# Cached keys issued by SyncE between the row stores, cached values later, one value block earlier

**Profile.** How to read it: one execution, slowest core, us unless ns; L and a number is a source line. 1 busy time by engine, 2 the same in 40 slices (tenths; PEclk the granted TensorE clock), 3 DMA queues, 4 the chain that set the end, 5 groups by cost and what they waited for, 6 DMA issues and landing times. The chain is left out here.

```text
span 2873.9 us, 63141 instructions
## 1 busy us (share of the span) xinstructions
PE 2710.0 (94%) x27386; PEld 2236.1 (78%) x27386; DVE 1263.2 (44%) x2829; ACT 994.7 (35%) x1993; POOL 455.7 (16%) x382
## 2 busy tenths in 40 slices
PE   6999977999999999999988999999999999999997
PEld 3776665566666666666655888899999999999986
DVE  2121123577777777777765101044322222222556
ACT  2122211555555555555544110123222112221453
POOL 0000000111111111211111111111222222222243
PEclk9999998999999999999987999999999999999999
DMA  3204133001010000101001101021111111111134
GB/s 156 90 8 142 76 128 123 24 4 38 3 38 21 19 29 12 38 3 38 13 15 44 48 32 48 32 97 52 52 47 49 44 44 44 51 44 44 48 118 137
DMA packets 69165, 150.07 MB, mean 52 GB/s; under 512 B 6048, under 2 KB 45216, under 8 KB 64704
## 3 DMA queue, kind: packets, MB, share of 16 engines
q1 hardware_dynamic: 65760, 137.14, 14.3%
q10 hardware_dynamic: 3168, 9.44, 1.1%
HBM read 130.02 MB, written 16.54 MB: 51 GB/s over the span
## 5 line engine op out<-in xcount | busy, mean ns | idle before, releaser
L2089 POOL TENSOR_TENSOR end_w_low<-end_w_raw,end_w_high 128x1024 fp32r<-128x1024 f32 x112 | 273.0, 2437 | 1040.4 <-ACT end_w_high L2257 1040.4
L1650 PE MATMUL psum<-hT,rkv_w 128*64 128x256 f32 (+1 forms) x3072 | 412.2, 395 | 10.2 <-DMA rkv_w<-in_w_pair 8.9
L154 PE MATMUL psum<-end_ff,end_w_high 128*128 128x352 f32 x1536 | 367.1, 322 | 0.0
L1650 PEld LDWEIGHTS psum<-hT,rkv_w 128*64 128x64 f32 x3072 | 212.6, 138 | 114.5 <-issue 30.1
L154 PEld LDWEIGHTS psum<-end_ff,end_w_high 128*128 128x128 f32 x1536 | 266.2, 188 | 0.0
L154 PE MATMUL psum<-end_ff,end_w_low 128*128 128x352 f32 x768 | 246.5, 321 | 0.0
L2257 ACT ACTIVATE end_w_high<-end_w_raw 128x1024 fp32r<-128x1024 f32 x112 | 117.8, 1052 | 357.0 <-PE psum L154 290.1
L2161 PE MATMUL psum<-end_h_high,end_w_high 128*128 128x352 f32 x744 | 240.6, 323 | 0.8 <-POOL end_w_low L2089 0.8
L2161 PE MATMUL psum<-end_h_high,end_w_low 128*128 128x352 f32 x744 | 240.4, 323 | 0.0
L2467 DVE TENSOR_TENSOR rwkv_out<-rwkv_out,psum 128x352 f32<-128x352 f32 x192 | 99.7, 521 | 237.9 <-PE psum L154 237.9
L2161 PE MATMUL psum<-end_h_low_rest,end_w_high 128*128 128x352 f32 x465 | 150.8, 324 | 0.0
(11 more groups left out here) (351 smaller groups left out, 5439.1 us busy)
## 6 DMA issues: line engine op xcount, KB each, us to landing
end_w_raw<-in_w_ff SPq DMA_DIRECT2D x64, 512.0 KB, 3.3
rkv_w<-in_w_pair SPq DMA_DIRECT2D x24, 512.0 KB, 4.1
end_w_raw<-in_w_ple SPq DMA_DIRECT2D x24, 512.0 KB, 3.7
rwkv_out<-in_kc ACTq DMA_DIRECT2D x4, 2048.0 KB, 17.0
end_w_raw<-in_w_mix SPq DMA_DIRECT2D x16, 512.0 KB, 3.7
w_qk<-in_w_qk SPq DMA_DIRECT2D x3, 1536.0 KB, 6.5
w_kv<-in_w_kv SPq DMA_DIRECT2D x3, 1536.0 KB, 9.8
rwkv_out<-in_xT SPq DMA_DIRECT2D x2, 2112.0 KB, 11.2
```

Of the source, the lines that this page charges most:

```text
L154: last = nc.tensor.matmul(acc[:, n, 0:TT], a[:, k, :], b[:, k, at], start=k == 0 and b is x_hi and a is w_hi, stop=k == kt - 1 and a is w_lo)
L1650: mm = nc.tensor.matmul(ahead[half[a], 0:width(v)], w3[:, k, n * P + a * C:n * P + a * C + C], hT[:, k, cols(v)], start=k == 0, stop=k == ...
L2089: nc.gpsimd.tensor_tensor(w_lo[:, s, :], raw[:, s, :], w_hi[:, s, :].bitcast(F32), ALU.subtract).then_inc(split_lo, 1)
```

**Starting point.**

| what | value |
| --- | --- |
| median of 3 runs | 2875.29 us (2874.15 to 2878.52) |
| profiled execution, its own time | 2876.02 us |
| its span in the profile | 2873.9 us |
| granted TensorE clock, mean | 0.981 of full speed |
| TensorE busy (PE) | 2710.0 us, 94% |
| VectorE busy (DVE) | 1263.2 us, 44% |
| ScalarE busy (ACT) | 994.7 us, 35% |
| granted clock and PE busy, 340 to 360 us | 0.91, 17.88 of 20 us |
| granted clock and PE busy, 400 to 440 us | 0.82, 25.24 of 40 us |

**Computes.**

```python
def dilated_attn_sample(q, k, v, kv_cache, dilation, n_back):
    N, T = q.shape[:2]
    L = kv_cache.shape[1]
    keys = jnp.concatenate([kv_cache[:, :, 0], k], axis=1)
    vals = jnp.concatenate([kv_cache[:, :, 1], v], axis=1)
    idx = L + jnp.arange(T)[:, None] - dilation * jnp.arange(n_back + 1)[None, :]
    ...
    kg = keys[:, idx].astype(jnp.float32)
    vg = vals[:, idx].astype(jnp.float32)
    s = jnp.einsum('nthe,ntjhe->nthj', q.astype(jnp.float32), kg) * ATTN_SCALE
    ...
    o = jnp.einsum('nthj,ntjhe->nthe', e / den, vg)
    return o, (m + jnp.log(den))[..., 0]

def decoder_layer(x, p, wkv0, shift0, kv_caches, prm):
    ...
    for gi in range(N_GROUPS):
        d = DILATIONS[gi]
        ...
        if kv_caches is None:
            o, l = dilated_attn_prompt(qg, kg, vg, d, n_back)
        else:
            o, l = dilated_attn_sample(qg, kg, vg, kv_caches[gi], d, n_back)
    alpha = jax.nn.softmax(jnp.stack(lses, axis=2), axis=2)
    attn = jnp.einsum('ntgh,ntghe->nthe', alpha, jnp.stack(outs, axis=2))
```

**Patch.** SyncE, and no longer ScalarE, issues the loads of cached keys, behind the row store of a turn. The first group's two loads (512 KB each) go out in turn 0; the second group's 4 MB in eight pieces of 512 KB, one in each turn; the third group's in eight pieces of 512 KB, two in each of turns 0 to 3. The three late loads of cached values (3 MB, 1.5 MB, 1.5 MB) stood at the third group's start (two) and in its turn 6 (one); they now go out in its turns 4, 5 and 6. One value block of the third group moves to turn 3, so that the last one is in turn 5 and not in turn 6.

```diff
--- before.py
+++ after.py
@@ -249,8 +249,11 @@
 
 
 QK_TURNS = (1, 1, 2, 2, 2, 2, 1, 1)
-V_TURNS = {0: (1, (1, 1, 1, 1, 1, 1, 1, 2)), 2: (2, (2, 2, 1, 1, 1, 1, 1, 0))}
+V_TURNS = {0: (1, (1, 1, 1, 1, 1, 1, 1, 2)), 2: (2, (2, 2, 1, 2, 1, 1, 0, 0))}
 ROWS = 4
+KEY_PIECES = (((((0, slice(0, DB)), (1, slice(0, DB))),) + ((),) * 7),
+              tuple(((t // 4, slice(2 * (t % 4), 2 * (t % 4) + 2)),) for t in range(8)),
+              tuple(tuple((t // 2, slice(4 * (t % 2) + b, 4 * (t % 2) + b + 2)) for b in (0, 2)) if t < 4 else () for t in range(8)))
 
 
 def attention_groups(nc, top, psum, hT, x_in, gain, cst_sb, wa, wb, ins, outs, qkv, vnew, K, att, ident, scratch, scores, arrive, wa_in, wb_in, tables_in, v_first, v_second):
@@ -296,6 +299,15 @@
         with nc.Block() as block:
             @block.sync
             def _(sp):
+                def cached_keys(g, pieces):
+
+                    if g == 0:
+                        sp.wait_ge(norm.normed, KT)
+                    else:
+                        sp.wait_ge(up_full, g)
+                    for hp, b in pieces:
+                        sp.dma_start(K[g][:, hp, b, :, 0:NCACHE], ins[f"kc{g}"][:, hp, b, :, :]).then_inc(k_in, 16)
+
                 for dst, src, loaded in v_first:
                     sp.dma_start(dst, src).then_inc(loaded, 16)
                 sp.wait_ge(full[0], 3)
@@ -312,9 +324,6 @@
                         sp.dma_start(wb[:, :], ins["w_kv"][g + 1]).then_inc(wb_in, 16)
                     else:
                         sp.wait_ge(up_full, g)
-                        sp.wait_ge(kept[1], 32)
-                        for dst, src, loaded in v_second[:-1]:
-                            sp.dma_start(dst, src).then_inc(loaded, 16)
                     rows = scratch.rearrange("(i r) c -> r i c", r=STEP[g])
                     for t in range(NB):
                         out_s.wait(sp, "o", at(g, t))
@@ -325,12 +334,15 @@
                             lo = BL if g == 1 and both(g, t) else 0
                             dst = rows[first(g, t), lo:lo + BL, g * STG:(g + 1) * STG]
                         sp.dma_start(dst, stage[:, t % ROWS, :]).then_inc(stored[t % ROWS], 16)
-                        if g == GROUPS - 1 and t == NB - 2:
-                            sp.wait_ge(v_full[g], NB + 1)
-                            for dst, src, loaded in v_second[-1:]:
-                                sp.dma_start(dst, src).then_inc(loaded, 16)
-                            sp.wait_ge(v_evac[g], NB + 1)
-                            sp.dma_start(outs["v_all"][g], vtok[:, :, :]).then_inc(kept[g], 16)
+                        cached_keys(g, KEY_PIECES[g][t])
+                        if g == GROUPS - 1 and t >= 4 and t - 4 < len(v_second):
+                            if t == 4:
+                                sp.wait_ge(kept[1], 32)
+                            if t == 6:
+                                sp.wait_ge(v_evac[g], NB + 1)
+                                sp.dma_start(outs["v_all"][g], vtok[:, :, :]).then_inc(kept[g], 16)
+                            dst, src, loaded = v_second[t - 4]
+                            sp.dma_start(dst, src).then_inc(loaded, 16)
                         if g == 0 and qk_at(t) < 3 * NT <= qk_at(t + 1):
                             sp.wait_ge(full[1], 3 * NT)
                             sp.dma_start(wa[:, :], ins["w_qk"][2]).then_inc(wa_in, 16)
@@ -454,7 +466,7 @@
 
                 def sample_scores(g):
                     tt = 1 if g == 0 else DS
-                    pe.wait_ge(k_in, 32 * g + 32)
+                    pe.wait_ge(k_in, 16 * sum(len(p) for turns in KEY_PIECES[:g + 1] for p in turns))
                     pe.wait_ge(k_new, 2 * g + 2)
                     pe.wait_ge(q_up, 2 * g + 2)
                     if g < GROUPS - 1:
@@ -509,15 +521,6 @@
                 act_s.begin(act)
                 copy_s.begin(act)
 
-                def cached_keys(g):
-
-                    if g == 0:
-                        act.wait_ge(norm.normed, KT)
-                    else:
-                        act.wait_ge(up_full, g)
-                    for hp in range(2):
-                        act.dma_start(K[g][:, hp, :, :, 0:NCACHE], ins[f"kc{g}"][:, hp, :, :, :]).then_inc(k_in, 16)
-
                 def evacuate(g, m):
                     i, n = divmod(m, NT)
                     act.wait_ge(full[g], m + 1)
@@ -544,8 +547,6 @@
                     weights(g, 0)
                     for t in range(NB):
                         copied(g, t)
-                        if t == 0:
-                            cached_keys(g)
                         if more:
                             evacuate(g + 1, qk_at(t))
                         if t + 1 < NB:
```

**After the run.** The kernel needs nearly the same time, 0.27% more.

The changed kernel takes 2885.65 us (median of 11 runs, 2880.47 to 2889.32), the kernel before, in the same session, 2878.10 us (11 runs, 2872.08 to 2881.96). The ratio is 1.0027, with a 95% interval of 1.0018 to 1.0036: slower by 7.6 us.

A forecast was written before the change was run, and what follows sets the result against it. The prediction took TensorE to set the pace around the change; its terms, -2.1 + 5 + 1 + 1.5 + 1.5, summed to about +7 us, so 2882 us, range 2874 to 2888.

The forecast's parts named there:

- the wait for the last 512 KB of the second group's keys: End of the second group: copy, two issues and landing of the last key piece leave TensorE waiting, about +5 us.
- The clock after the gap: Second group's end: a lower TensorE clock once TensorE has waited for keys, perhaps +1 us.
- The stall in the third group's turn one: Third group's start: TensorE's 2.15 us idle before its transposes goes once SyncE issues the keys, -2.1 us.
- The moved block: Third group's end: the value block no longer hides ScalarE's copy and exponentials in turn six, leaving gaps, +1.5 us.
- The backlog: Third group's end: value loads from turn four queue ahead of the last row stores, may add 1 to 2 us.

**Why the prediction was right.**

**The main cause is the wait for the last 512 KB of the second group's keys.** The prediction named it as its largest term: the last piece is issued behind the row store of turn seven, TensorE needs it at once for the sample scores, and copy, two issues and landing make about 5 us of idle. The trace of the changed kernel shows 5.48 us of it. With that one piece issued a turn earlier, and all else as changed, the kernel took 2876.29 us, 0.9994 of the kernel before (0.9985 to 1.0003), against 1.0027 (1.0018 to 1.0036) for the change: the 7.6 us of loss are gone. The other traces agree: the scores wait 5.5 to 5.8 us in all three kernels that load a piece in turn seven (the changed one, the one with the key part alone and the one with only the value block put back), and not at all in the three that don't. The Trainium skill's page "DMA: Bandwidth & Descriptors", section "Rules for kernel authors", advises to issue a DMA early, compute, and wait on it late; the traces agree, with 4.6 us from the late piece's issue (342.82) to the scores (347.45), and no wait where it went out 7.7 us ahead.

**The clock after the gap was under-sized.** The prediction allowed 1 us. The sample scores took 6.4 to 6.6 us behind the wait and 3.81 us without it, 2.6 to 2.8 us more; the granted clock was 0.56 from 348 to 354 us, after 6 us in which TensorE was busy for 0.55. From the last row copy of the second group to the first of the third, wait and clock together cost 7.0 us in the changed kernel (5.4 of idle time, 1.5 of slower matmuls) and 8.5 to 8.6 us in the two others that wait (5.6 to 5.8 and 2.8 to 2.9). The Trainium skill's page "TensorE: Matmul & The Clock Gate", section "What's actually happening", says that the clock is gated by how busy the engine has been, which this agrees with.

**The stall in the third group's turn one went, but the time came back as slower matmuls.** The prediction put -2.1 us on it, and the 2.15 us wait of the transposes is gone in the trace. In the two kernels with SyncE's keys and the old block order, TensorE's idle time from the row copy of turn zero to that of turn three fell from 4.00 to 2.0 us, but the same matmuls were busy for 30.94 us at a granted clock of 0.95, against 29.44 us at 1.00: one value block took about 5.5 us in place of 4.2. Only 0.5 us was left as gain (32.95 and 32.96 against 33.44). The changed kernel had two such blocks of 5.67 us, needed 34.43 and gained nothing. The stall also did not need the move to SyncE. With ScalarE still issuing the keys and only the value part changed (value loads from turn four on, one block earlier), ScalarE's issue of the two 2 MB key loads took 6.27 us instead of 12.98, and the stall was gone too: the 4.5 MB of value loads in flight beside the keys had drawn out the issue.

**The moved block cost more than forecast, by the clock and not by gaps.** The prediction gave 1.5 us to the gaps that the earlier value block leaves. From the third group's row copy of turn zero to that of turn seven, TensorE's idle time is 7.3 us in the three kernels with the moved block and 6.6 us in the two with SyncE's keys and the old order: 0.7 us of gaps. But the same 256 matmuls were busy for 54.9 us in two of the three and 57.8 us in the changed kernel, against 52.7 us with the old order, at granted clocks of 0.90, 0.85 and 0.94. So the move cost 2.9 us there in two traces and 5.8 us in the third, nearly all of it matmuls at a lower clock, which the prediction left out of this term. With the block alone put back the changed kernel took 2880.43 us, 5.2 us less than the 2885.65 of the change (the ratios to the kernel before, 1.0011 and 1.0027, have intervals that just overlap).

**The backlog is not settled.** The prediction gave 1 to 2 us to value loads queued ahead of the last row stores. With the old block order the late value loads cost nothing that shows: loads from turn four on (2880.43 us, 1.0011) and loads at the group's start (2882.00 us, 1.0013) don't differ, and the stretch from the last row copy to the next block's first load was 9.82 and 10.95 us. With the moved block it was 11.8 to 12.4 us, 12.07 in the changed kernel against 10.92 before, so 1.2 us longer. Every run with the moved block also has the late loads, so which of the two causes this is not shown.

**The total was closer than its parts, and partly by luck.** The sum was about +7 us, and the measured difference is 7.6 us. In the traces of the two kernels the touched stretches grew by more than that: 7.0 us at the second group's end, 5.6 us in the third group's turns and 1.2 us at the block's end, 13.7 us in all. Against this, the changed kernel came to the second group's last row copy 3.1 us earlier, where the prediction expected no change, and its profiled execution is 3.7 us above the median of the 11.

**What stays open.** The four traces with keys on SyncE reach the second group's last row copy 2 to 3 us before that of the kernel before (342.0 to 343.1 against 345.1 us), with fewer stretches at a lower clock around 245 to 270 us. That the spread-out key loads cause this is not shown: the kernel with the value part alone runs the same program as the kernel before up to this mark, and its trace reaches it at 348.0 us, so two executions differ there by 2.9 us without any change. For the same reason it is open why the kernel with the key part alone lost only 3.7 us, though its trace shows 8.5 us more between the last row copy of the second group and the first of the third. Taking back the late piece gained 9.4 us and taking back the moved block 5.2 us, together more than the loss of 7.6 us; no run took back both, so whether the rest of the change makes the kernel faster is not known either.

**What to carry to other kernels.**

When a load is split into pieces tied to the turns of a loop, look at the piece of the last turn: what comes next waits for it, and the price is its whole way from issue to landing (4.6 us here for 512 KB). Let the last piece go out ahead of its reader by more than that; one turn earlier was enough here, with 7.7 us. Count the slower clock behind a gap as well as the gap. A block of matmuls that seems free to move can cost more that way than by the idle time it leaves: 0.7 us of gaps here, beside 2.2 to 5.1 us of slower matmuls.

**What the runs showed of the hardware that was not expected.**

A wait of 5.5 to 5.8 us cost 7.0 to 8.6 us, since the matmuls behind it ran at a lower granted clock (0.56 behind the wait of the changed kernel, where 128 small matmuls took 6.63 us against 3.81). The same 256 matmuls of the third group's turns were busy for 50.88 us at a granted clock of 0.97 and for 57.78 us at 0.85. An engine that issues a large DMA can be held by the traffic of others: the same two 2 MB loads held ScalarE for 12.98 us beside 4.5 MB of other loads and for 6.27 us without them, and SyncE issued one 512 KB piece in 0.43 us.
